# Attention stage of a hybrid decoder layer in another order: queries first, bands beside the gated heads, the last head's chunks between output units

### Which function is being tuned?

```python
proj = jnp.einsum('bsd,de->bse', x, w_in)            # 2048 -> 4368 columns
q_g, k_g, v_g, g_g, gk_lo, q_s, k_s, v_s = jnp.split(proj, pts, axis=-1)
gk = jax.nn.log_sigmoid(gk_lo @ w_gk2 + b_gk) / 16
# gated heads (4 heads, dk 128, dv 256), a state carried from chunk to chunk:
#   o = (q*exp(b)) @ S + tril((q*decay) @ k.T) @ v ;  S = S*exp(b_last) + (k*exp(b_last-b)).T @ v
#   o = rms_norm(o) * norm_w * silu(g_out)
# bands (16 query heads of 64, 2 key heads, window 128, sinks):
#   p = exp(q @ k.T / 8) over the block before and the own block, masked
#   o = p @ v / (sum(p) + exp(sink))
mix = concatenate([gla_out, swa_out]) @ w_out
x = layer_norm(ALPHA * x + mix)
ff = square(relu(x @ w_up)) @ w_down
x = layer_norm(ALPHA * x + ff)
```

### What was edited?

The band queries of both key heads come first, with the gates' decay units between the first half of them. The bands of both key heads form one list of 32 units, spread over the second half of the queries and the four gated heads; the chunks of a head run at 0.9 a unit beside the next head's projections; the scores `attn` of a head stand behind its third gate unit and before its fourth. The last head's chunks stand between output units of the first two quarters: each unit is opened with 14 of its 16 matmuls (`opre`) and ended two units later (`opost`) with the two that need the last head. The last head's gated blocks are transposed on the matrix engine and copied by the scalar engine (`turn`) instead of by DMA. In the last head the banks are set by hand. The weight ring's order, the residual loads and the late output weights' load (behind the last gate unit, not the last query unit) follow.

```diff
 def gla_order(hd):
     o = [("kproj", hd, 0), ("kproj", hd, 1), ("qproj", hd, 0), ("qproj", hd, 1)]
-    return o + [("vproj", hd, tq) for tq in range(4)] + [("gproj", hd, tq) for tq in range(4)]
+    return o + [("vproj", hd, tq) for tq in range(4)] + [("gproj", hd, 0)]
+def gate_order(hd):
+    return [("gproj", hd, tq) for tq in (1, 2)]
 def chunk_order(hd):
-    return iter([("attn", hd)] + [("chunk", hd, t) for t in range(8)])
+    return iter([("chunk", hd, t) for t in range(8)])
...
+def last_head_order():
+    units = [(q, t) for q in range(2) for t in range(4)]
+    o = []
+    for i, unit in enumerate(units):
+        o.append(("opre", *unit))
+        if i > 1:
+            o.append(("opost", *units[i - 2]))
+        if i:
+            o.append(("turn", i - 1))
+        o.append(("chunk", 3, i))
+    return o + [("opost", *units[6]), ("opost", *units[7])]
 def attention_order(p):
...
-    o += weave([("vband", 0), ("kband", 0), ("vband", 1), ("kband", 1), ("lowgate", 0), ("lowgate", 1), ("decay", 0), ("decay", 1)], (old, 1.0))
-    o += [("edge",)]
-    o += weave(swa_proj_order(0), (old, 1.0))
-    o += list(old)
-    b0, b1 = band_order(0), band_order(1)
-    g0, g1, g2, g3 = [chunk_order(hd) for hd in range(4)]
-    o += weave(gla_order(0), (b0, 0.75))
-    o += weave(gla_order(1), (b0, 0.4), (g0, 1.0)) + list(g0)
-    o += weave(gla_order(2), (b0, 0.3), (g1, 1.0)) + list(g1) + list(b0)
-    o += weave(gla_order(3), (g2, 1.0)) + list(g2)
-    o += [("residual", t) for t in range(4)]
-    for i, unit in enumerate(swa_proj_order(1)):
-        o.append(unit)
-        o += take(g3, 2 if i == 4 else 1)
-        if i >= 4:
-            o += take(b1, 2)
-    o += list(g3)
+    o += weave([("vband", 0), ("kband", 0), ("vband", 1), ("kband", 1), ("lowgate", 0), ("lowgate", 1)], (old, 1.0))
+    gates = iter([("decay", half, hd) for half in range(2) for hd in range(4)])
+    o += weave(swa_proj_order(0), (gates, 1.0), (old, 1.0))
+    o += list(old) + [("edge",)]
+    bands = iter(list(band_order(0)) + list(band_order(1)))
+    o += weave(swa_proj_order(1), (bands, 0.75))
+    for hd in range(4):
+        before = chunk_order(hd - 1) if hd else iter([])
+        first = gla_order(hd)
+        if hd == 2:
+            o += [("residual", 2), ("residual", 3)]
+        rate = 0.85 if hd < 2 else 0.75
+        o += weave(first[:4], (bands, rate), (before, 0.9))
+        if hd == 3:
+            o += [("residual", 0), ("residual", 1)]
+        o += weave(first[4:], (bands, rate), (before, 0.9)) + list(before)
+        o += gate_order(hd) + [("attn", hd), ("gproj", hd, 3)]
+    o += list(bands) + last_head_order()
+    if p == 0:
+        o.append(("carry",))
+    o += [("affine", 0)] + [("residual", t) for t in range(4, 8)]
...
-    for q in range(4):
+    for q in (2, 3):
         for t in range(4):
             o.append(("oproj", q, t))
-            if q < 2:
-                o += take(b1, 1)
...
+            if (q, t) == (2, 0):
+                o.append(("turn", 7))
...
+            def opre(p, q, t):
+                if q == 0:
+                    h.wait_ge(*at("mixed", p, 0, t))
+                    h.wait_ge(*at("mixed", p, 1, t))
+                    h.wait_ge(*at(f"mixgla{t}", p, 2, t))
+                if t == 0:
+                    for kh in range(2):
+                        h.wait_ge(*ring_at(("wo", p, q, kh)))
+                bk = bank_of(4 + t, ("oproj", p, q, t), ("z1", p, q, t))
+                for kc in [*range(8, 16), *range(6)]:
+                    h.matmul(bk[:, :], lhsT=mix(p)[:, kc, t * 128:(t + 1) * 128], rhs=out_weight(p, q, kc), start=kc == 8, stop=False, skip_group_check=True)
+            def turn(p, t):
+                bk = bank_of((3 * t + 2) % 4, ("turn", p, t), ("turned", p, t))[:, :].bitcast(BF16)
+                h.wait_ge(*at("gated", p, 3, t))
+                for j in range(2):
+                    ins = h.transpose(bk[:, j * 128:(j + 1) * 128], gla_h[t % 4][:, j * 128:(j + 1) * 128], ident_b[:])
+                full(ins, "turn", p, t)
+            def opost(p, q, t):
+                if q == 0:
+                    h.wait_ge(*at("turned", p, t))
+                bk = seat["oproj", p, q, t]
+                for kc in (6, 7):
+                    ins = h.matmul(bk[:, :], lhsT=mix(p)[:, kc, t * 128:(t + 1) * 128], rhs=out_weight(p, q, kc), start=False, stop=kc == 7, skip_group_check=True)
+                full(ins, "oproj", p, q, t)
...
# scalar engine, chunk
-                h.wait_ge(*at("S_f", p, hd, t))
-                done(h.copy(S_b[:, hd, :], S_f[:, hd, :]), "S_b", p, hd, t)
+                if hd < 3:
+                    h.wait_ge(*at("S_f", p, hd, t))
+                    done(h.copy(S_b[:, hd, :], S_f[:, hd, :]), "S_b", p, hd, t)
...
+                if hd == 3:
+                    h.wait_ge(*at("S_f", p, hd, t))
+                    done(h.copy(S_b[:, hd, :], S_f[:, hd, :]), "S_b", p, hd, t)
...
# late output weights
-                h.wait_ge(*at("ps", "sproj", p, 1, 1, 3))
+                h.wait_ge(*at("ps", "gproj", p, 3, 3))
```

More of the change, by code:

```diff
@@ L390, in write_program @@
         for p in range(2):
-            ring += [("kv", p), ("qs", p, 0), ("qs", p, 1)]
+            ring += [("kv", p)] + [("qs", p, i) for i in range(4)]
             ring += [(k, p, hd) for hd in range(4) for k in ("wkq", "wv", "wg")]
-            ring += [("qs", p, 2), ("qs", p, 3)] + [("wo", p, q, kh) for q in range(2) for kh in range(2)]
+            ring += [("wo", p, q, kh) for q in range(2) for kh in range(2)]
             for s in range(4):
@@ L417, in bank, with bank_of @@
                 uses[0] += 1
+                for event in held[i]:
+                    h.wait_ge(*at(*event))
+                held[i] = emptied
+                seat[key], place[key] = ps[i], i
+                return ps[i]
+            def bank_of(i, key, *emptied):
                 for event in held[i]:
@@ L538, in lowgate, with decay @@
                 full(gate_mms(bk, XV[p][:, :, half * 512:(half + 1) * 512]), "lowgate", p, half)
[L540 to L545, removed]
+            def decay(p, half, hd):
+                bk = bank(("decay", p, half, hd), ("gexp", p, half, hd))
+                if hd == 0:
+                    h.wait_ge(*at("low_a", p, half))
+                full(h.matmul(bk[:, :], lhsT=wgk2_b[:, hd * 128:(hd + 1) * 128], rhs=gkloT[:, half * 512:(half + 1) * 512], start=True, stop=True), "decay", p, half, hd)
             def sproj(p, g, half, c):
@@ L596, in chunk @@
                 hb, half = hd % 2, t // 4
-                bo = bank(("out", p, hd, t), ("gated", p, hd, t))
+                bo = (bank_of(3 * t % 4, ("out", p, hd, t), ("gated", p, hd, t)) if hd == 3
+                      else bank(("out", p, hd, t), ("gated", p, hd, t)))
                 if t % 4 == 0:
@@ L603, in chunk @@
                 full(h.matmul(bo[:, 0:256], lhsT=qtT[hb][:, t * 128:(t + 1) * 128], rhs=S_b[:, hd, :], start=False, stop=True), "out", p, hd, t)
-                bu = bank(("upd", p, hd, t), ("S_f", p, hd, t))
+                bu = (bank_of((3 * t + 1) % 4, ("upd", p, hd, t), ("S_f", p, hd, t)) if hd == 3
+                      else bank(("upd", p, hd, t), ("S_f", p, hd, t)))
                 if t % 4 == 0:
@@ L642, in blend, with out_weight @@
                 full(ins, "denom", p, g, b)
+            def out_weight(p, q, kc):
+                if q < 2:
+                    return slot(("wo", p, q, kc // 8), 512)[:, kc % 8, :]
+                return late_w(p, (q - 2) * 2 + kc // 8)[:, kc % 8, :]
+            def opre(p, q, t):
[22 more added lines that the diff above has]
+                full(ins, "oproj", p, q, t)
             def oproj(p, q, t):
@@ L648, in oproj @@
                     h.wait_ge(*at("mixed", p, 1, t))
-                    h.wait_ge(*at(f"mixgla{t % 4}", p, 3, t))
-                if t == (0 if q < 2 else t):
+                    h.wait_ge(*at(f"mixgla{t % 4}", p, 2, t))
+                    h.wait_ge(*at("turned", p, t))
+                if q > 1 and t == 0:
                     for kh in range(2):
-                        h.wait_ge(*(ring_at(("wo", p, q, kh)) if q < 2 else at(f"wolate{q * 2 + kh - 4}", p)))
-                w = [slot(("wo", p, q, kh), 512) for kh in range(2)] if q < 2 else [late_w(p, (q - 2) * 2 + kh) for kh in range(2)]
+                        h.wait_ge(*at(f"wolate{q * 2 + kh - 4}", p))
                 bk = bank(("oproj", p, q, t), ("z1", p, q, t))
-                full(chain16(bk[:, :], lambda kc: mixT[:, kc, t * 128:(t + 1) * 128], lambda kc: w[kc // 8][:, kc % 8, :]), "oproj", p, q, t)
+                full(chain16(bk[:, :], lambda kc: mixT[:, kc, t * 128:(t + 1) * 128], lambda kc: out_weight(p, q, kc)), "oproj", p, q, t)
             def x1turn(p, t):
@@ L818, in tensor_program @@
             own = {"vband": vband, "kband": kband, "lowgate": lowgate, "decay": decay, "sproj": sproj, "kproj": kproj, "qproj": qproj,
```

(55 more changed lines are left out.)

### Where does the old version spend its time?

One profiled execution on the slowest core, in us unless ns is written; L12 is line 12 of the kernel. 1 busy time (PEld: TensorE's weight loads), 2 busy tenths in 40 slices (PEclk: granted clock), 3 DMA queues, 4 the chain that ended last, 5 costly groups with the idle time before them and its releaser, 6 DMA issues.

```text
span 2587.0 us, 37930 instructions; the slowest of 8 cores (2579.3 to 2587.0 us)
## 1 busy us (share of the span) xinstructions
PE 2506.8 (97%) x13221; PEld 1254.9 (49%) x13440; DVE 1453.5 (56%) x1724; ACT 805.1 (31%) x1575; POOL 305.9 (12%) x288
## 2 busy tenths in 40 slices
PE   6999999999999999999999999899999999999998
PEld 3545666344444444444444677344444444444443
DVE  3544543576564554554579444476565465464478
ACT  2414554334303303303303455433311411411412
POOL 2100000000130120120130000000022022022020
PEclk9999999999999999999999999999999999999999
DMA  9785445754456456456498544753746546446463
GB/s 143 107 128 84 79 82 128 141 124 98 82 113 115 82 115 114 82 116 114 81 163 193 117 82 81 145 141 70 142 83 134 94 86 133 92 87 135 89 130 130
DMA packets 85894, 288.11 MB, mean 111 GB/s; under 512 B 34384, under 2 KB 53456, under 8 KB 54352
## 3 DMA queue, kind: packets, MB, share of 16 engines
q0 software_dynamic: 46464, 211.34, 48.1%
q1 hardware_dynamic: 39248, 74.34, 9.0%
HBM read 467.08 MB, written 23.07 MB: 189 GB/s over the span
## 4 chain that ended last, share of the span: by engine, by line
PE 88%; DVE 3%; issue 3%; ACT 3%; DMA 2%; POOL 0%; DVEq 0%; ACTq 0%; POOLq 0%; SPq 0%
PE psum L688 28%; PE psum L769 27%; PE psum L429 26%; PE psum L798 2%; ACT spare L829 1%; PE psum L496 1%; DMA xreg<-xT_own 1%; DVE racc L1099 1%; DMA rexu<-w_gate 1%; DVE rext L1096 1%; PE psum L664 1%; ACT rext L829 1%; DVE racc L1114 1%; PE psum L624 1%; DMA xreg<-rexu 1%
## 5 line engine op out<-in xcount | busy, mean ns | idle before, releaser
L429 PE MATMUL psum<-xreg,wring 128*128 128x512 bf16 x1619 | 369.0, 382 | 8.7 <-DVE rexu L1099 4.6
L429 PE MATMUL psum<-wring,xreg 128*128 128x256 bf16 (+1 forms) x2578 | 349.4, 293 | 2.9 <-DVE rexu L1099 1.9
L688 PE MATMUL psum<-xreg,wring 128*128 128x512 bf16 x1412 | 327.9, 379 | 1.5
L1096 DVE TENSOR_TENSOR racc<-racc,psum 128x1024 f32<-128x1024 f32 (+1 forms) x194 | 222.5, 1170 | 161.8 <-PE psum L769 161.3
L769 PE MATMUL psum<-wring,xreg 128*128 128x512 bf16 x1382 | 307.3, 379 | 1.4
L429 PEld LDWEIGHTS psum<-wring,xreg 128*128 128x128 bf16 x2592 | 250.3, 98 | 93.4 <-issue 15.1
L429 PEld LDWEIGHTS psum<-xreg,wring 128*128 128x128 bf16 x1664 | 161.6, 99 | 197.8 <-issue 18.4
L1038 ACT COPY misc<-psum 128x512 f32<-128x512 f32 x60 | 35.2, 586 | 606.1 <-PE psum L688 606.1
L688 PEld LDWEIGHTS psum<-xreg,wring 128*128 128x128 bf16 x1440 | 140.9, 98 | 169.9
L769 PEld LDWEIGHTS psum<-wring,xreg 128*128 128x128 bf16 x1408 | 137.9, 98 | 166.0
L688 PE MATMUL psum<-rext,spare 128*128 128x512 bf16 x938 | 215.2, 379 | 1.2
(11 more groups left out here) (156 smaller groups left out, 2905.9 us busy)
## 6 DMA issues: line engine op xcount, KB each, us to landing
wring<-w_up POOLq DMA_DIRECT2D x64, 1024.0 KB, 10.1
wring<-w_down POOLq DMA_DIRECT2D x60, 1024.0 KB, 8.3
wring<-w_gla POOLq DMA_DIRECT2D x26, 1024.0 KB, 9.4
racc<-x_own SPq DMA_DIRECT2D x16, 1024.0 KB, 16.1
y<-racc SPq DMA_DIRECT2D x15, 1024.0 KB, 5.4
rext<-r_saved SPq DMA_DIRECT2D x12, 1024.0 KB, 8.2
xreg<-xT_prev POOLq DMA_DIRECT2D x16, 512.0 KB, 24.2
xreg<-xT_own POOLq DMA_DIRECT2D x16, 512.0 KB, 21.5
```

What stands on the lines that cost most here:

```text
L429: ins = h.matmul(out, lhsT=lhs(kc), rhs=rhs(kc), start=kc == 0, stop=kc == 15)
L688: ins = h.matmul(bk[:, :], lhsT=left[:, kc * 128:(kc + 1) * 128], rhs=right[:, kc, :], start=kc == 0 and before is None, stop=kc == 7, ski ...
L1096: return h.tensor_tensor(out, in0, in1, op)
```

### How fast was the old version?

| what | value |
|---|---|
| time, median of 3 runs | 2589.58 us |
| the profiled execution's own time | 2588.56 us |
| its span, slowest core (core 2) | 2587.0 us |
| spans of the 8 cores | 2579.3 to 2587.0 us |
| mean granted clock of the cores | 0.993 to 0.997 |
| PE (matmul) busy | 2506.8 us, 97% |
| DVE (vector) busy | 1453.5 us, 56% |
| ACT (scalar) busy | 805.1 us, 31% |
| POOL busy | 305.9 us, 12% |

### What was expected?

The matrix engine, busy 97% of the span, bounds the kernel. Savings of 25 us idle plus 8.6 us clock, 33.6 at most, against 3 us of transposes and some 6 us of waits: 24 us less, 2565 us, range 2556 to 2579.

### Faster or slower?

Change in run time: +1.2%.

| | before | after |
|---|---|---|
| time, median | 2589.51 us | 2619.0 us |
| ratio, 95% interval | | 1.0115 [1.0095, 1.0134] |
| span of the slowest core (core 2 in both) | 2587.0 us | 2618.1 us |
| PE busy | 2506.8 us | 2517.5 us |
| PE idle (span less busy) | 80.2 us | 100.6 us |

The 31.1 us of span are 20.4 us more idle and 10.7 us more busy. Busy time grows because matmuls ran at the lower clock; the added transposes are under 2 us of it.

A forecast was written before the change was run, and what follows sets the result against it.

The forecast's parts named there:

- Spreading the second pass's decays over the queries: Second pass's start: 4.0 us idle, chiefly one 3.6 us wait, and up to 3.4 us of clock should shrink.
- new short waits: Cost set against the saving, in the last head and at the fuller vector and scalar engines: some 6 us.
- The last head's stretch: Last head, both passes: serial tail nearly vanishes; 7.4 and 7.7 us idle, 1.6 and 3.6 us of clock.
- The waits behind the masked scores: Between heads: a gate unit after attention scores removes 3.1 us of waits and a similar part of 3.3 us idle.
- The strongest way to slower: Last head: sixteen steps miss the gating chain by a microsecond, two late weight loads of 5 us; 26 us cost, 2594 us.
- The clock at the start of the second pass: Start of the second pass, decays spread over query units: up to 3.4 us lost to lower clock should shrink.
- The transposes: Cost on the matrix engine: 32 added transposes at the 98 ns of a weight load, 3 us.

The follow-up runs named there:

- both edits: Changed kernel with the eighth chunk behind the next head's second gate unit and the second pass's decays ahead of the band queries: 2581.78 us, ratio 0.9962.

### Why was the prediction wrong?

The prediction said 2565 us, 24 us less; the kernel took 2619.0 us, 29.5 us more (ratio 1.0115 [1.0095, 1.0134]).

**Main cause.** The new order puts the seventh and eighth chunk of heads 0 to 2 right behind one another, behind the next head's first gate unit. The eighth needs the state the seventh leaves, and the matrix engine waits 4.3 to 4.6 us for it at each of six places. It waits 28.0 us for state copies in all, and at each place it then runs for a while at the lower of its two clocks (1.2 GHz, a granted clock of 0.50): at the first, 32 matmuls that had taken 3.49 us took 6.01 us behind the wait. With the eighth chunk moved behind one more unit and nothing else changed, the waits were 7.4 us and the time 2587.8 us, 1.30% or 33.7 us less. That is more than the whole measured loss.

**Where the 4.5 us come from.** The state update and its copy take 0.4 us each. They stood in the in-order streams of the vector and scalar engines behind the gate unit's exponentials and, at one border, a band's exponentials and masks. With those two streams alone put in another order, the matrix engine's order unchanged, each such wait fell to 1.1 to 1.3 us and the time by 21.2 us.

**Second cause.** Spreading the second pass's decays over the queries was predicted to win up to 7.4 us of idle and clock. It cost more than it won on the slowest core. The scalar engine's first query copy writes into memory that the pass before is still storing, and waited 28.1 us for that store. Before the change the decays stood ahead of that copy; now four decays stood behind it, took four of the eight PSUM banks, and the matrix engine stopped for 14.8 us after four query units instead of running on (4.9 to 12.1 us on the other cores). With the decays of that pass put back first, that wait vanished, the 3.6 us wait they were meant to remove came back, and the time fell by 0.36%, 9.3 us. The two 95% intervals just overlap, 1.0079 [1.0057, 1.01] against 1.0115 [1.0095, 1.0134], but in the traces the stage of that pass is 9.6 us shorter.

**The step that failed.** The prediction allowed "some 6 us" for new short waits "in the last head and at the fuller vector and scalar engines". It took the losses of the old order from the rows and checked that the new order removes them, but it did not write the new order out. Laid out as a list, it shows the back-to-back pair at three borders of each pass. The eight chunks were to be spread at 0.9 over nine projection units, which would place all eight; but the spreading is done in two calls, over four units and over five, and each drops its fraction (3.6 and 4.5), so that seven are placed and the eighth is appended. The new waits were 28.0 us at state copies, 14.8 us at the store and 4.4 us at banks, 47 us, and the lower clock at the six borders is worth some 14 us more (0.17 x 15 us busy at five of them, 0.09 x 15 at the sixth): 61 us by this estimate, which is the 29.5 us of loss plus the some 30 us that the old order's waits and clock were worth.

**What held.** The last head's stretch of the first pass had 7.4 us idle in 40 before, and 0.26 us in 40 after, with the clock at 1.00 instead of 0.96; in the second pass 7.7 us became 2.4 us (1700 to 1740 us), and 0.91 became 1.00. The waits behind the masked scores, 3.1 and 2.8 us, are gone. What the waits at the last head were for stood in no row of the prediction, and the trace before bears its reading out: 5.0 us for gated blocks and 1.2 us for a state copy in the first pass. The strongest way to slower, as the prediction put it, was the last head's steps missing their chain and late weights; the trace shows neither as a cause. That this way, at 2594 us, also led to a slower kernel was luck.

**The size of the saving.** Even with both causes mended the kernel took 0.9962 [0.9948, 0.9976] of the time before, 9.8 us less and not 24. Waits of 6.0 us remain in the first pass's stage, which before had 12.3, and that stage is 5.5 us shorter. In the second 14.1 us remain of about 16, and it is 1.1 us longer. Of these 20.1 us, 3.8 us are the old waits at the decays, which this kernel has again, and the other some 16 us are new short ones and those of the last head, where 6 us were allowed for both passes: too small by some 10 us even without the two causes. The clock at the start of the second pass, which was to give back up to 3.4 us, gave back nothing: with the decays first it was 0.57 over the 8 us at the end of the old wait and behind it, much as before the change (0.58 over 8 us), and 0.81 over 14 us more in which the engine was never idle. No run shows why. The transposes were oversized: two take 0.11 us, 32 take 1.8 us and not 3.

### What carries over to other kernels?

When a change is an order of units woven from several lists, write the new list out and look at each seam: a weave at a rate under one leaves units over, and they land back to back, where a recurrent chain has nothing to hide behind. Then read the same list as each of the other engines does; a short operation on the chain waits for everything listed ahead of it in that engine's in-order stream, so what matters is what stands before it and not how long it is. And where a buffer is first written beside a late store, whatever is moved behind that write is held with it, and the PSUM banks that it has yet to read stay taken.

### What did the runs show of the hardware?

At each of the six waits of 4.3 to 4.6 us, in a stage otherwise busy, the granted clock fell, in the last microseconds of the wait or just behind it. At the first it was 1.00 from 345 to 348 us, in the wait, and 0.50 from 349 to 355 us, almost all of it busy. In the stretch of 20 us around such a border the mean was 0.83 at five of six places and 0.91 at the sixth; with the eighth chunk moved and waits of at most 1.2 us it was 1.00 from 200 to 500 us. In 1420 to 1430 us, the end of the wait of 14.8 us and the first matmuls after it, the mean was 0.50, which is 1.2 of 2.4 GHz. The Trainium skill, "TensorE: Matmul & The Clock Gate", section "What's actually happening", names these two states and says that the throttled one is the default which activity releases; the trace agrees, with its 0.50 after 14.8 us without work. So each wait of 4.5 us cost the kernel more than itself: 33.7 us went with 20.6 us of waits. A third value, 0.81, stood for 14 us at the start of the second pass in the kernel with both edits, with the engine busy throughout; it is neither of the two levels, and no run shows what brought it.

A store of 1 MB at the start of the second pass took 20.5 us to land while weights were loaded too, against a median of 5.5 us for the 15 stores of this kind. Its issue at 1404.41 us stood behind a transposing DMA in the same queue that took 10.32 us to issue; before the change that issue took 9.83 us, and the copy that needs the store came late enough not to wait. Whether the store would have been in time in another place of the queue was not tried.
